# Memory norm applied at the eviction, recurrence steps reordered, gate tiles loaded ahead of the residual

## The edit

- Start: the first weight tile, the small inputs and a quarter of the memory are loaded first. The memory is rounded and split with its gain only; its inverse root multiplies the results of the memory products at their eviction, which moves from ScalarE to VectorE. The squares are added on VectorE and summed by three matmuls in the second group; the sums of x move from the third to the fourth group.
- Recurrence: the last level no longer computes Tt; QKT, kd, kg and qd follow levels 1 and 2; a weight rounding that falls due ahead of the exponentials or of XS comes after them; one low part moves from level 2 to level 4.
- Borders: two pairs of gate tiles are loaded before the residual; the rounding for the cross projection starts tile by tile once the output projection has ended, with the next weight tile's rounding and split after half of it, and the last tile's squares after it.

```diff
@@ -590,13 +576,16 @@
 
         @block.sync
         def _(sp):
+            sp.dma_start(ring[:, 0, :], t["weights"][0]).then_inc(w_full[0], 16)
+            sp.dma_start(small[:, :], t["small"]).then_inc(mem_in, 16)
+            sp.dma_start(memT[:, 0:4, :], t["memT"][:, 0:4, :]).then_inc(mem_in, 16)
+            sp.dma_start(ring[:, 1, :], t["weights"][1]).then_inc(w_full[1], 16)
+            sp.dma_start(memT[:, 4:KD, :], t["memT"][:, 4:KD, :]).then_inc(mem_rest, 16)
+            sp.dma_start(ring[:, 2, :], t["weights"][2]).then_inc(w_full[2], 16)
+            sp.dma_start(ring[:, 3, :], t["weights"][3]).then_inc(w_full[3], 16)
             sp.dma_start(const[:, :], t["consts"]).then_inc(consts_in, 16)
-            sp.dma_start(small[:, :], t["small"]).then_inc(consts_in, 16)
-            sp.dma_start(memT, t["memT"]).then_inc(mem_in, 16)
-            for k in range(R):
-                sp.dma_start(ring[:, k, :], t["weights"][k]).then_inc(w_full[k], 16)
             sp.dma_start(X, t["xT"]).then_inc(x_in, 16)
-            sp.dma_start(wba, t["w_ba"]).then_inc(ba_in, 16)
+            sp.dma_start(wba, t["w_ba"]).then_inc(x_in, 16)
             def next_tile(i, k):
...
@@ -748,8 +737,11 @@
             pool.wait_ge(at["done"], HEADS)
             for b in range(F_SLOTS):
                 pool.wait_ge(fill_out[b], 16 * (2 * N_FILL // F_SLOTS))
+            for b in range(2):
+                pool.wait_ge(merged, b + 1)
+                pool.dma_start(gate2[b], t["gate_in"][:, b].rearrange("g p n -> p g n")).then_inc(gate_in[b], 16)
             pool.dma_start(X, t["xT"]).then_inc(x_moved, 16)
-            with pool.Fori(0, KD // 2) as i:
+            with pool.Fori(1, KD // 2) as i:
                 for b in range(2):
                     src = t["gate_in"][:, bass.ds(i * 2 + b, 1)].rearrange("g o p n -> p (g o) n")
                     pool.wait_ge(merged, i * 2 + (b + 1))
...
-        def mix_add(dve, c):
-
-            dve.wait_ge(sq_ready, 4 * NORMS.index("mix") + c + 1)
-            nc.vector.tensor_tensor(H[:, 0:4, :], H[:, 0:4, :], H[:, 4 * c:4 * c + 4, :], ALU.add)
+        def quarter_add(dve, name, sq, c):
+
+            dve.wait_ge(sq_ready, 4 * NORMS.index(name) + c + 1)
+            nc.vector.tensor_tensor(sq[:, 0:4, :], sq[:, 0:4, :], sq[:, 4 * c:4 * c + 4, :], ALU.add)
             dve.drain()
 
-        def mix_last(dve):
-            nc.vector.tensor_tensor(H[:, 0:2, :], H[:, 0:2, :], H[:, 2:4, :], ALU.add)
+        def quarter_last(dve, sq):
+            nc.vector.tensor_tensor(sq[:, 0:2, :], sq[:, 0:2, :], sq[:, 2:4, :], ALU.add)
             dve.drain()
-            nc.vector.tensor_tensor(H[:, 0, :], H[:, 0, :], H[:, 1, :], ALU.add)
+            nc.vector.tensor_tensor(sq[:, 0, :], sq[:, 0, :], sq[:, 1, :], ALU.add)
             dve.drain().then_inc(sq_added, 1)
 
+        def mem_pe(pe):
+            pe.wait_ge(sq_added, 1)
+            nc.tensor.matmul(psum[:, 4, 0:MEM], ones, mem_sq[:, 0, :], start=True, stop=True)
+            for m in range(2):
+                mm = nc.tensor.matmul(psum[:, 5, m:m + 1], mem_sq[:, 0, m * P:(m + 1) * P], ones[:, 0:1],
+                                      start=True, stop=True)
+            mm.then_inc(ss_ready, 1)
+
         def mix_pe(pe):
-            pe.wait_ge(sq_added, 1)
+            pe.wait_ge(sq_added, 2)
             for b in range(2):
                 mm = nc.tensor.matmul(psum[:, 4 + b, 0:HN], ones, H[:, 0, b * HN:(b + 1) * HN], start=True, stop=True)
-            mm.then_inc(ss_ready, 1)
...
-            pe.wait_ge(consts_in, 32)
-
...
-            norm_pe(pe, "mem", mem_sq)
-
+            pe.wait_ge(w_rounded, 1)
+            for n in range(3):
+                if n == 1:
+                    pe.wait_ge(w_split, T_MV + 1)
+                for k in range(4):
+                    if n == 0:
+                        pe.wait_ge(src_rounded, S_MEM + k + 1)
+                    if n == 2:
+                        pe.wait_ge(src_split, S_MEM + k + 1)
+                    cols = slice(k * 512, (k + 1) * 512)
+                    w = (e_lo[T_MV % R] if n == 1 else hi_of(T_MV))[:, cols]
+                    for m in range(2):
+                        mm = nc.tensor.matmul(psum[:, m, :], (hm_lo if n == 2 else hm_hi)[:, k, m * P:(m + 1) * P],
+                                              w, start=(k == 0 and n == 0), stop=False)
+            mm.then_inc(tile_done, 1)
             for g in range(4):
-                if g == 2:
+                if g == 3:
                     mix_pe(pe)
                 if g >= 2:
                     pe.wait_ge(mv_free, g - 1)
-                for kq in range(4):
+                for kq in range(1 if g == 0 else 0, 4):
                     tile = T_MV + 4 * g + kq
+                    if g == 1 and kq == 2:
+                        pe.wait_ge(consts_in, 16)
+                        mem_pe(pe)
                     pe.wait_ge(w_split, tile + 1)
-                    if g == 0:
-                        pe.wait_ge(src_split, S_MEM + kq + 1)
                     for k in range(4):
+                        if g == 0:
+                            pe.wait_ge(src_split, S_MEM + 4 * kq + k + 1)
                         cols = slice(k * 512, (k + 1) * 512)
...
@@ -999,11 +1006,13 @@
                     wait_first(s["a_x"], c * (LEVELS - 1) + lv)
                     for p in range(HP):
                         for on in HALF:
-                            nc.tensor.matmul(left(bG)[on, p, :], Tt[on, p, :], XS[on, p, :], start=True, stop=True)
-                    for p in range(HP):
-                        for on in HALF:
-                            mm = nc.tensor.matmul(left(bK)[on, p, :], XS[on, p, :], Tt[on, p, :],
+                            mm = nc.tensor.matmul(left(bG)[on, p, :], Tt[on, p, :], XS[on, p, :],
                                                   start=True, stop=True)
+                    if lv + 1 < LEVELS:
+                        for p in range(HP):
+                            for on in HALF:
+                                mm = nc.tensor.matmul(left(bK)[on, p, :], XS[on, p, :], Tt[on, p, :],
+                                                      start=True, stop=True)
                     mm.then_inc(s["p_rt"], 1)
...
-            norm_squares(act, memT, mem_sq)
+            def round_mem(c):
+                for k in range(4 * c, 4 * c + 4):
+                    nc.scalar.activation(hm_hi[:, k, :], memT[:, k, :], ACT.Copy, scale=sml("g_mem")[:, k:k + 1])\
+                        .then_inc(src_rounded, 1)
+                norm_squares(act, memT, mem_sq, c)
+
+            def mem_rt():
+                act.wait_ge(ss_ready, SUMS["mem"])
+                act.wait_ge(consts_in, 16)
+                nc.scalar.activation(mem_root, psum[:, 4, 0:MEM], ACT.Sqrt, bias=eps, scale=1.0 / D)
+                nc.scalar.activation(mem_token, psum[:, 5, 0:2], ACT.Sqrt, bias=eps, scale=1.0 / D)\
+                    .then_inc(root_ready, 1)
+
+            def mix_rt():
+                act.wait_ge(ss_ready, SUMS["mix"])
+                nc.scalar.activation(root, psum[:, 4:6, 0:HN], ACT.Sqrt, bias=eps, scale=1.0 / D)\
+                    .then_inc(root_ready, 1)
+
             round_w(0)
+            act.wait_ge(mem_in, 32)
+            round_mem(0)
             round_w(1)
-            norm_root(act, "mem")
-            for c in range(4):
-                act.wait_ge(norm_ready, c + 1)
-                nc.scalar.activation(hm_hi[:, 4 * c:4 * c + 4, :], memT[:, 4 * c:4 * c + 4, :], ACT.Copy)\
-                    .then_inc(src_rounded, 1)
-            act.wait_ge(x_in, 16)
-            norm_squares(act, X, H)
-            act.wait_ge(lam_step, 1)
-            nc.scalar.activation(lamb[:, 2:4], lamb[:, 0:2], ACT.Exp).then_inc(lam_step, 1)
-            for g in range(4):
-                for kq in range(4):
-                    round_w(T_MV + 4 * g + kq + 2)
-                if g == 1:
-                    norm_root(act, "mix")
-                if g >= 2:
-                    act.wait_ge(stage_out[g % 2], 16)
-                nc.scalar.activation(stage[g % 2], psum[:, 2 * (g % 2):2 * (g % 2) + 2, :], ACT.Copy)\
-                    .then_inc(mv_free, 1)
-                act.drain().then_inc(staged, 1)
+            act.wait_ge(mem_rest, 16)
+            round_mem(1)
+            for n in range(2, T_MK + 2):
+                round_w(n)
+                if n < 4:
+                    round_mem(n)
+                elif n < 8:
+                    if n == 4:
+                        act.wait_ge(x_in, 32)
+                    norm_squares(act, X, H, n - 4)
+                    if n == 7:
+                        mem_rt()
+                elif n == 8:
+                    act.wait_ge(lam_step, 1)
+                    nc.scalar.activation(lamb[:, 2:4], lamb[:, 0:2], ACT.Exp).then_inc(lam_step, 1)
+                elif n == 13:
+                    mix_rt()
             for n in range(KD):
                 round_w(T_MK + n + 2)
```

(180 more changed lines are left out.)

## The computation

```python
def rmsnorm(x, g):
    xf = x.astype(jnp.float32)
    y = xf * lax.rsqrt(jnp.mean(xf * xf, axis=-1, keepdims=True) + RMS_EPS)
    return (y * g.astype(jnp.float32)).astype(x.dtype)
...
def gated_delta_rule(q, k, v, g, beta, s0, chunk):
    ...
    a_mat = jnp.where(strict, bc[..., :, None] * kk * decay, 0.0)
    rhs = jnp.concatenate([vc * bc[..., None], kc * (bc * jnp.exp(G))[..., None]], axis=-1)
    sol = lax.linalg.triangular_solve(a_mat, rhs, left_side=True, lower=True, unit_diagonal=True)
    ...
def memory_kv(mem, norm_g, w_mk, w_mv):
    hm = rmsnorm(mem, norm_g)
    shp = mem.shape[:2] + (MEM_HEADS, MEM_HEAD_DIM)
    return (hm @ w_mk).reshape(shp), (hm @ w_mv).reshape(shp)
...
def trunk_layer(x, lp, layer, mem_k, mem_v, conv_prev, gdn_state, k_past, v_past):
    h = rmsnorm(x, lp['norm_mix_g'])
    qkv, z, b_raw, a_raw, dq, dk, dv, gate_a, gate_b = jnp.split(h @ lp['w_in'], split_pts, axis=-1)
    o_a, conv_new, s_new = gdn_branch(qkv, z, ...)
    o_b = diff_branch(dq, k_rows, v_rows, k_past, v_past, lam)
    merged = jax.nn.sigmoid(gate_a) * (o_a @ lp['w_branch_a']) + jax.nn.sigmoid(gate_b) * (o_b @ lp['w_branch_b'])
    x = x + merged @ lp['w_out']
    x = x + cross_attend(rmsnorm(x, lp['norm_cross_g']), mem_k, mem_v, lp['w_mq'], lp['w_mo'])
    hf = rmsnorm(x, lp['norm_ffn_g']).reshape(bsz * t, D_MODEL)
    x = x + peer_ffn(hf, ...)
```

## Where the time went without the edit

| what | value |
|---|---|
| median of 3 runs (lowest to highest) | 5094.73 us (5093.61 to 5103.94) |
| profiled execution, its span | 5086.02 us, 5084.5 us |
| TensorE (PE) busy | 4937.9 us, 97% of the span |
| VectorE (DVE), ScalarE (ACT) busy | 3119.1 us (61%), 1607.9 us (32%) |
| granted TensorE clock, mean | 0.989 |
| TensorE busy in the first 50 us, granted clock there | 25.21 us, 0.85 |
| weight tile, issue to landing (1024 KB) | 4.9 us |
| rounding of one weight tile (ScalarE), low part of one (VectorE) | 1.9 us, 2.3 us |

### Its profile

One profiled execution on the slowest core, in us unless ns is written; L12 is line 12 of the kernel. 1 busy time (PEld: TensorE's weight loads), 2 busy tenths in 40 slices (PEclk: granted clock), 3 DMA queues, 4 the chain that ended last, 5 costly groups with the idle time before them and its releaser, 6 DMA issues.

```text
span 5084.5 us, 83451 instructions
## 1 busy us (share of the span) xinstructions
PE 4937.9 (97%) x35997; PEld 4784.1 (94%) x35997; DVE 3119.1 (61%) x3919; ACT 1607.9 (32%) x1776; POOL 741.0 (15%) x606
## 2 busy tenths in 40 slices
PE   8999999999999999999899999999999999999998
PEld 6999988889999999988899999999999999999998
DVE  5455544444555343323489988887665577777777
ACT  4444422223444221222222234443222222222222
POOL 0100000000000000000000033333443222222221
PEclk9999999999999999999999999999999999999999
DMA  6422233223333432231222378889998899998985
GB/s 232 170 99 102 98 88 90 80 79 125 106 106 109 161 117 85 84 108 67 111 107 100 110 281 329 318 329 344 342 346 299 303 329 330 330 340 330 330 325 208
DMA packets 262923, 1010.01 MB, mean 199 GB/s; under 512 B 47744, under 2 KB 127744, under 8 KB 176640
## 3 DMA queue, kind: packets, MB, share of 16 engines
q1 hardware_dynamic: 177696, 547.93, 30.9%
q0 software_dynamic: 68832, 442.58, 22.8%
q10 hardware_dynamic: 16128, 15.60, 0.9%
HBM read 918.77 MB, written 87.24 MB: 198 GB/s over the span
## 4 chain that ended last, share of the span: by engine, by line
PE 74%; DVE 12%; DMA 8%; ACT 2%; issue 1%; DVEq 1%; ACTq 0%; POOL 0%; SPq 0%; POOLq 0%; PEldq 0%
PE psum L1317 20%; PE psum L932 12%; PE psum L1127 11%; PE psum L1239 8%; PE psum L903 8%; PE psum L1144 3%; DMA tmp<-in_u,eidx 3%; DVE e_lo L2111 2%; DMA arena<-in_u,tiu 2%; PE psum L880 2%; PE psum L865 2%; DVE arena L2276 1%; DMA arena<-in_u,eidx 1%; DVE tmp L2276 1%; PE psum L1285 1%
## 5 line engine op out<-in xcount | busy, mean ns | idle before, releaser
L2111 DVE TENSOR_TENSOR e_lo<-ring,e_hi 128x2048 fp32r<-128x2048 f32 x270 | 618.8, 2292 | 288.7 <-ACT e_hi L1592 272.6
L1592 ACT ACTIVATE e_hi<-ring 128x2048 fp32r<-128x2048 f32 x270 | 517.8, 1918 | 811.4 <-PE psum L1317 653.2
L1239 PE MATMUL psum<-h_hi,e_hi 128*128 128x384 f32 x2032 | 697.0, 343 | 31.8 <-DVE e_lo L2111 30.7
L1317 PE MATMUL psum<-c_hi,e_hi 128*128 128x384 f32 x2048 | 686.8, 335 | 14.0 <-DVE H L2356 9.4
L1239 PE MATMUL psum<-h_hi,e_lo 128*128 128x384 f32 x2048 | 689.6, 337 | 0.0
L1239 PE MATMUL psum<-h_lo,e_hi 128*128 128x384 f32 x2032 | 686.1, 338 | 0.0
L1317 PE MATMUL psum<-c_lo,e_hi 128*128 128x384 f32 x2048 | 685.4, 335 | 0.0
L1317 PE MATMUL psum<-c_hi,e_lo 128*128 128x384 f32 x2048 | 685.3, 335 | 0.0
L932 PE MATMUL psum<-p_hi,e_lo 128*128 128x272 f32 x1792 | 517.3, 289 | 0.0
L1239 PEld LDWEIGHTS psum<-h_hi,e_hi 128*128 128x128 f32 x2032 | 383.1, 189 | 38.5 <-DVE e_lo L2111 18.8
L1317 PEld LDWEIGHTS psum<-c_hi,e_hi 128*128 128x128 f32 x2048 | 385.3, 188 | 19.3 <-DVE e_lo L2111 9.9
(11 more groups left out here) (461 smaller groups left out, 10409.1 us busy)
## 6 DMA issues: line engine op xcount, KB each, us to landing
ring<-in_weights SPq DMA_DIRECT2D x200, 1024.0 KB, 4.9
ring<-in_uT SPq DMA_DIRECT2D x128, 1024.0 KB, 5.3
ring<-in_v SPq DMA_DIRECT2D x128, 1024.0 KB, 8.9
hid<-tmp POOLq DMA_DIRECT2D x128, 192.0 KB, 6.0
gates<-arena POOLq DMA_DIRECT2D x12, 2048.0 KB, 9.4
arena<-hid SPq DMA_DIRECT2D x32, 768.0 KB, 11.2
arena<-gates SPq DMA_DIRECT2D x32, 768.0 KB, 15.4
gate_in<-tmp ACTq DMA_DIRECT2D x64, 136.0 KB, 4.8
```

The costliest lines, as they stand in the source:

```text
L1239: mm = nc.tensor.matmul(psum[:, 2 + r % 2, 0:ND], w, h[:, c, 0:ND], start=(c == 0 and i == 0), stop=(c == KD - 1 and i == 2))
L1317: mm = nc.tensor.matmul(psum[:, d, 0:ND], w, c[p // 2][:, 2 * (p % 2) + r, :], start=(first and r == 0 and j == 0), stop=(last and r == 1 ...
L1592: nc.scalar.activation(hi_slot(n, reg), e_raw[n % R], ACT.Copy).then_inc(w_rounded, 1)
L2111: nc.vector.tensor_tensor(e_lo[n % R], e_raw[n % R], as_f32(hi_slot(n, reg)), ALU.subtract)\
```

## Forecast, written ahead of the run

The prediction took TensorE, busy 97% of the span, to bound the kernel. Its terms, 20 + 5.7 + 8 + 4 + 3 = 41 us, of which 38 were kept, gave 5057 us, range 5043 to 5076.

## Timing with the edit

Run time went down by 1.1%.

The changed kernel takes 5042.95 us (median of 4 runs, 5039.9 to 5051.17); the kernel before took 5097.09 us beside it (4 runs, 5093.61 to 5103.94). The ratio is 0.9891, 95% interval 0.9879 to 0.9904: about 54 us faster by the medians (49 to 62 by the interval). The two profiled executions differ less: 5086.02 us before, 5051.17 us after. Of the kernel before this is a quick execution, of the changed one the slowest of its four.

The account below looks back on a forecast made before the run.

Parts of the forecast that it names:

- start 20 us: Start: first product 19 us earlier, with the later gap 24 us, less 4 us taken back, net 20 us.
- recurrence 13.7: Recurrence: 5.7 us from the dropped last-level product for Tt plus about 8 us from waits removed.
- merge 4: Merge: loading the gates before the residual removes TensorE's 3.9 us wait, counted as 4 us.
- cross projection 3: Cross projection: the 5.2 us wait shrinks by about 3 us, as the rounding no longer follows a weight tile.
- Nothing in the second half changes: Second half, the experts: claimed no change, so no gain was counted there.
- sum of 41 us: Whole kernel: 20 + 5.7 + 8 + 4 + 3 = 41 us, of which the forecast kept 38.
- 5.7 for the product: Recurrence, last level's product for Tt: a fifth of the 28.7 us of 720 records, 5.7 us.
- 8 for waits: Recurrence, waits of lines 995 and 1002, 10.0 us: earlier exponentials, later rounding and later QKT, kd, kg, qd remove about 8.
- I took back 4 us: Start: 4 us deducted because ScalarE and VectorE pace the first four tiles and the fifth queues behind the residual's transfer.
- as the forecast feared: Start, slower case: fifth weight tile behind the residual stalls TensorE until about 50 us; part of 45 us lost, slower 0.02.
- a way to a slower kernel: Start, slower case: VectorE's scaled evictions slow the memory groups; part of 45 us lost, giving 5100 us, slower 0.02.

Follow-up runs that it names:

- second trace of the changed kernel: Trace from timing the whole change again, unaltered, against the kernel before: 5044.37 us (4 runs) beside 5095.2, ratio 0.9906.
- third trace of before: Trace of the kernel before, unaltered, timed beside itself: lots of 5097.22 and 5099.87 us, ratio 0.9997; the traced execution took 5094.32 us.

## Afterwards

### Why the prediction came out as it did: the stages summed to what was forecast, and the gain did not stop there

The kernel was forecast 38 us faster than the 5095 us of the kernel before, at 5057 us with a range from 5043 to 5076. The forecast added up four stages (start 20 us, recurrence 13.7, merge 4, cross projection 3) and put the second half, the experts, at nothing. The change brought about 54 us in the first comparison (5097.09 to 5042.95) and 51 in the second (5095.2 to 5044.37). The first median is a hair below the range and the second just inside it, which is chance; that the gain is 13 to 16 us larger than forecast is not. Two steps failed. "Nothing in the second half changes", with the stages' sum taken as the whole gain, leaves 9 to 15 us out, and their cause stays open. And the recurrence and the start were mis-sized in opposite directions, by some 5 and 7 us; that the sum of 41 us agrees with the 39 to 42 us measured ahead of the experts is partly luck.

**The main cause: TensorE reaches the experts 39 to 42 us earlier, because it waits less there and is spared products, in the recurrence above all (18 to 20 us).** Three traces of the kernel before reach the experts at 2527.3, 2526.4 and 2527.6 us, two of the changed one at 2488.3 and 2485.4. This is the located part of the gain. The terms:

- *Recurrence, forecast 13.7 us (5.7 for the product and 8 for waits), measured 18 to 20.* With only this part changed the nine blocks take 540.3 us in place of 560.4. With only the last level's product for Tt left out they take 556.2, and three waits per block (4.7, 4.8 and 5.2 us in total) stay. In the whole change they are gone. So the product is worth 4 us and, by difference, the order of the steps some 16: I mis-sized both, the waits by counting on 8 of the 10 us of two waits, and the product by its busy time. I had also left out the third wait, for VectorE's first Bl (the masked matrix of a level), which fell with the others; that the exponentials ahead of the weight rounding removed it was not tested apart. Some 2 us come back behind the recurrence, where the wait for the rows of V grew from 0.5 to 2.9 us.
- *Start, forecast 20 us, measured 13.* The first product came at 9.56 us, forecast 10.5, before at 29.29. I took back 4 us and should have taken back more than 10. Behind the first product the idle time of TensorE grew from 7.9 to 11.9 us and its busy time from 201.5 to 204.3. The waits there are the second tile's 2.0 us for its low part, the fifth tile's 2.9 (its transfer lands behind the residual, as the forecast feared), the ninth tile's 4.6 and one of 2.3 in the key tiles. The dearest, the ninth tile's, was named in the forecast only as a way to a slower kernel, without a price of its own: the eviction moved to VectorE, where the squares' addition (2.42 us) and the reciprocal (1.77 us) stand ahead of it, so the third group of tiles found no free accumulator. The clock adds to it: below, the granted share (the figure behind the five engines' busy times) is 0.83 in the 20 us that hold that wait.
- *Merge, forecast 4 us, measured 6.7 (5.8 in the second trace of the changed kernel).* The wait of 3.9 us fell to 0.3, which is 3.6 us; the rest is clock, which I left out. The same 1539 matmuls were busy 196.7 us at a granted clock of 0.98 before and 193.6 us at 1.00 after.
- *Cross projection, forecast 3 us, measured 2.1 to 4.4 for the output projection, the cross projection and the memory attention together.* The first wait shrank from 5.2 to 1.8 us, and a second of 2.1 us (0.5 in the second trace) arose where the weight tile's split now stands between the eighth and ninth low parts.

Windows of the start behind the first product (stretch: its length, busy us of PE, PEld, DVE, ACT and POOL with their counts, granted clock, DMA share, GB/s), the kernel before:

```profile
29.29:238.70 209.41, 201.50 (x1220) 178.19 (x1220) 113.67 (x83) 92.86 (x78) 11.99 (x22) 0.96 0.51 184
```

and the changed kernel, whole and in pieces:

```profile
9.56:225.80 216.24, 204.30 (x1227) 179.21 (x1227) 135.90 (x124) 94.54 (x79) 12.02 (x22) 0.97 0.59 220
...
20.00:40.00 20.00, 17.07 (x70) 13.47 (x68) 11.20 (x13) 11.05 (x14) 0.00 (x0) 0.93 1.01 424
40.00:60.00 20.00, 20.00 (x84) 16.49 (x85) 15.46 (x13) 13.75 (x10) 0.00 (x0) 0.92 0.39 145
60.00:80.00 20.00, 15.38 (x58) 12.14 (x57) 14.38 (x11) 6.23 (x5) 1.61 (x2) 0.83 0.51 188
```

Windows of the merge, the kernel before:

```profile
1639.40:1842.30 202.90, 196.72 (x1539) 196.22 (x1538) 83.58 (x81) 59.87 (x53) 11.93 (x17) 0.98 0.43 150
```

and the changed kernel:

```profile
1609.20:1805.40 196.20, 193.59 (x1539) 193.11 (x1537) 83.51 (x81) 60.00 (x53) 11.98 (x17) 1.00 0.44 155
```

The mean of 0.98 says that the merge of the kernel before spent some microseconds at the lower level, 1.2 GHz; TensorE had been idle for the 2.3 and 3.9 us of its two waits there. After, with one wait of 2.3 us and one of 0.3, the stage runs at 2.4 GHz nearly throughout. So a wait shorter by 3.6 us brought 6.7 us here; with the border loads alone changed the stage takes 196.2 us at 1.00 too.

The queue at the start fits the Trainium skill, "DMA: Bandwidth & Descriptors", section "Queues, rings and completion order": on each DMA engine the descriptors of a ring are consumed in ring order, though a later one may finish its write before an earlier one. The trace agrees: the fifth weight tile, issued at 16.78 us, landed only when the 4352 KB of the residual, issued at 5.09 us on the same queue, were through, 26.7 us after their issue, and ScalarE could start on it at 35.58 us.

**Where the rest is, 9 to 15 us, stays open.** The timed medians less the first part leave about 2568 us for the experts in the kernel before (5097 - 1.5 - 2527) and about 2555 in the changed one (5043 - 1.5 - 2487). The traces show this difference only in part: the experts take 2557.2, 2557.5 and 2565.2 us in three traces of before, 2561.3 and 2558.0 in two of the changed kernel, and 2558.1, 2557.6 and 2566.8 with the start, the recurrence or the borders changed alone. Of these, the third trace of before (5094.32 us) and the second of the changed kernel (5045.0) lie nearest to their medians; they differ there by 7.2 us, the first traces by 4.1 us the other way. Of the 7.2 us, 3.4 are one wait of TensorE in the trace of before, for matrices that VectorE builds once gathered rows have arrived (VectorE had been idle for 6.0 us until they came; DVEq is VectorE's sequencer, and the figures are us in total, times and the longest):

```profile
PE psum L1285 <- DVEq L2307: 3.4, 1, 3.4
```

This wait stands in two of the three traces of before (3.4 and 3.6 us) and with the borders alone changed (3.7), and in none of the changed kernel's two. So few traces cannot say whether the change removed it or chance did.

The granted clock points to some of the rest. Recorded with each timed execution, it averages 0.9889 over 42 executions of the kernel before and 0.9914 over eight of the changed one; in their traces it averages 0.9897 and 0.9906. The gap is thus 0.0025 in the timed executions and 0.0009 in the traces, and the difference, 0.0016 of some 5070 us in which TensorE is busy nearly throughout, would be about 8 us. That is an estimate; no run shows whether the lower clock lengthened those executions or only came with waits that did.

That the rest comes from one part is not borne out: by the medians the parts bring 19.1, 25.5 and 9.5 us, together 54.1, against 50.8 for the whole, and no part's trace has experts shorter than 2557 us. That it comes from where a kernel stands in the comparison is refuted: the kernel before beside itself gives a ratio of 0.9997 [0.9987, 1.0006]. So the gain is real in the times, and 9 to 15 us of it by the medians are not located. How sure these are differs: the first comparison's interval, 49 to 62 us, lies above the located 39 to 42, the second's, 39 to 56, does not. The median that the forecast subtracted from, 5095 us, held (5095 to 5100 in later comparisons). The waits that it priced, however, were read from a quick execution of 5086 us, and what the slower ones hold beyond it was in no row.

### What to carry to other kernels

Where one engine is busy 97% of the span, add up its short waits that recur (here 0.5 to 0.8 us, three to a block, nine blocks) before its long ones: reordering the steps of the other engines brought about 16 us, four times as much as dropping a matmul group. When an eviction or a split moves to another engine, list what stands ahead of it in that engine's order at the moment when the accumulator is needed, since the wait comes back there. And read the rows of a forecast in traces of several executions, one of them near the median, with the stage that varies named.

### What the runs showed of the hardware that was not expected

- Of 720 small matmuls (64x64, float32) with 28.7 us of busy time in their records, 144 were left out, a busy share of 5.7 us; together with a subtraction on VectorE this brought 4.2 us.
- Executions of the same program repeat to 1.2 us over the first 2527 us (three traces of before) and differ by 8 us over the experts (2557.2 to 2565.2), in whose two long product stages the DMA share is 0.86 and 0.89. Whether the one causes the other was not tested. Between two of these traces (the second and third) the expert stage that ends at the second product group differed by itself, 973.4 against 981.7 us.
- With the borders alone changed the ten executions fall into two lots, six at 5083.4 to 5085.8 and four at 5091.9 to 5093.2 us; why is not known.
